# Order of work in two chunked recurrences, and where chunk 0's inputs are loaded

### What does this kernel compute?

```python
def hgrn2_chunk(S, inp):                      # state "a"
    q, k, v, logf = inp
    b = jnp.cumsum(logf, axis=1)
    decay = jnp.exp(jnp.where(incl[None, :, :, None, None], b[:, :, None] - b[:, None, :], -jnp.inf))
    attn = jnp.einsum('bthk,bshk,btshk->bhts', q, k, decay)
    o = jnp.einsum('bthk,bhkv->bthv', q * jnp.exp(b), S) + jnp.einsum('bhts,bshv->bthv', attn, v)
    b_end = b[:, -1:]
    S_new = jnp.exp(b_end[:, 0])[..., None] * S + jnp.einsum('bshk,bshv->bhkv', k * jnp.exp(b_end - b), v)
    return S_new, o

def gdn_chunk(S, inp):                        # state "g"
    q, k, v, beta, g = inp
    G = jnp.cumsum(g, axis=1).transpose(0, 2, 1)
    ratio = jnp.exp(jnp.where(incl, G[..., :, None] - G[..., None, :], -jnp.inf))
    L = jnp.where(strict, beta[..., :, None] * ratio * jnp.einsum('bhtk,bhsk->bhts', k, k), 0.0)
    sol = lax.linalg.triangular_solve(jnp.eye(C, dtype=L.dtype) + L, rhs,
                                      left_side=True, lower=True, unit_diagonal=True)
    u0, w = sol[..., :GD_DV], sol[..., GD_DV:]
    u = u0 - jnp.einsum('bhtk,bhkv->bhtv', w, S)
    attn = jnp.einsum('bhtk,bhsk->bhts', q, k) * ratio
    o = jnp.exp(G)[..., None] * jnp.einsum('bhtk,bhkv->bhtv', q, S) + jnp.einsum('bhts,bhsv->bhtv', attn, u)
    S_new = jnp.exp(G_end)[..., None] * S + jnp.einsum('bhsk,bhsv->bhkv', k * jnp.exp(G_end - G)[..., None], u)
    return S_new, o.transpose(0, 2, 1, 3)
```

### What was edited?

TensorE's filler work moves behind the spreads at most levels; VectorE and ScalarE are reordered to match. Chunk 0's keys, gates (Gb, Bb), decays (b_a) and decayed keys' source (k_a) get buffers in a tile `room` that lives through the whole mixer, and the last projection block loads them before it ends. The by-tokens block's staging tile shrinks from 4 to 3 slots, and the merge stage uses `room` for half of its gate tile.

```diff
@@ stage_by_tokens @@
-                    if c >= 4:
-                        act.wait_ge(stored, 16 * (c - 3))
-                    act.activation(st[:, c % 4, :], K.ps[:, c % 6, :], ACT.Copy).then_inc(out, 1)
+                    if c >= 3:
+                        act.wait_ge(stored, 16 * (c - 2))
+                    act.activation(st[:, c % 3, :], K.ps[:, c % 6, :], ACT.Copy).then_inc(out, 1)
...
@@ stage_conv_qkv, sync @@
+                sync.wait_ge(g_stored, 32)
+                for r, name in ((1, "Bb"), (0, "Gb")):
+                    sync.dma_start(K.early[name][:].rearrange("p h t -> p (h t)"),
+                                   K.scr["g_rows"][r:r + 1, 0:HEADS * P].to_broadcast([P, HEADS * P])).then_inc(early, 16)
+                sync.wait_ge(stored, 16 * n_norm)
+                for name, src in (("k_g", "gk"), ("b_a", "b_a"), ("k_a", "k_a")):
+                    sync.dma_start(K.early[name][:], K.scr[src].rearrange("(h p) t -> p h t", p=P)[:, :, 0:P]
+                                   ).then_inc(early, 16)
+                sync.wait_ge(early, 5 * 16)
...
@@ stage_recurrences, sync @@
                 def load_front(c):
+                    if c == 0:
+                        sync.dma_start(v_g[:], by_channels("gv", 0)).then_inc(in_vg0, 16)
+                        return
...
-                load_keys(0)
                 load_front(0)
-                load_decayed(0)
-                load_values(0)
                 load_keys(1)
                 load_decayed(1)
                 load_front(1)
+                load_values(0)
                 load_keys(2)
...
@@ scalar, chunk c @@
                         exp_to_end(c)
+                        keys(n)
                         exp_level(n, 1)
                     rectangle(c, 6)
+                    if more:
+                        values(n)
+                        exp_level(n, 2)
                     if t:
                         out_of("oa", t, oT[:, 0:HEADS, before], 3, "oa_out")
-                    if more:
-                        keys(n)
-                        values(n)
-                        exp_level(n, 2)
                     rectangle(c, 7)
...
@@ vector, chunk c @@
                     product(c, 2)
+                    if c >= 2:
+                        state_a(c - 2)
                     exponents(c, 4)
                     if t:
                         right_side(t)
+                    update_x(c, 2)
                     mask(c, 1)
-                    update_x(c, 2)
...
                         triangle(n)
-                        queries(n)
                     update_x(c, 5)
                     if more:
+                        queries(n)
                         masked_ratio(n)
...
                     product(c, 6)
-                    if more:
-                        exponents(n, 1)
                     state_g(t)
                     if more:
                         attention(n)
                     update_x(c, 6)
                     if more:
+                        exponents(n, 1)
                         exponents(n, 2)
...
                         first_x(n)
+                    update_y(c, 7)
+                    if more:
                         exponents(n, 3)
                         diagonal(n)
-                    update_y(c, 7)
-                    state_a(t)
+                state_a(LAST_CHUNK - 1)
...
@@ tensor, chunk c @@
                     a_level(c, 2)
+                    turn_decayed(t)
                     if t:
                         right_side(t)
-                    turn_decayed(t)
                     spread_x(c, 2)
                     spread_y(c, 2)
 
                     product(c, 3)
                     a_level(c, 3)
-                    solved(t)
                     spread_x(c, 3)
                     spread_y(c, 3)
+                    solved(t)
 
                     product(c, 4)
                     a_level(c, 4)
-                    if t:
-                        out_g(t)
                     if more:
                         k_by_k(n)
                     spread_x(c, 4)
                     spread_y(c, 4)
+                    if t:
+                        out_g(t)
 
                     product(c, 5)
                     a_level(c, 5)
+                    spread_x(c, 5)
+                    spread_y(c, 5)
                     state_g(t)
                     if more:
                         k_by_q(n)
-                    spread_x(c, 5)
-                    spread_y(c, 5)
 
                     product(c, 6)
                     a_level(c, 6)
+                    if more:
+                        turn_k(n)
+                    spread_x(c, 6)
+                    spread_y(c, 6)
+                    if more:
+                        turn_v(n)
                     if t:
                         out_a(t)
-                    if more:
-                        turn_k(n)
-                        turn_v(n)
-                    spread_x(c, 6)
-                    spread_y(c, 6)
 
                     product(c, 7)
                     a_level(c, 7)
                     if more:
                         turn_m(n)
                         a_level(n, 0)
-                    state_a(t)
                     spread_x(c, 7)
                     spread_y(c, 7)
+                    state_a(t)
                     if more:
                         a_level(n, 1)
```

More of the change, by code:

```diff
@@ L1142, in stage_by_tokens @@
         rounded, split = semaphores(nc, K, "bt_w_rounded", "bt_w_split")
-        st = ctx.enter_context(nc.sbuf_tensor("bt_st", [P, 4, HW], FP32))
+        st = ctx.enter_context(nc.sbuf_tensor("bt_st", [P, 3, HW], FP32))
         a_log = ctx.enter_context(nc.sbuf_tensor("bt_a_log", [P, HEADS], FP32))
@@ L1245, in _ @@
                     gp.wait_ge(out, c + 1)
-                    gp.dma_start(K.scr["v_a"][c * P:(c + 1) * P, :], st[:, c % 4, :]).then_inc(stored, 16)
+                    gp.dma_start(K.scr["v_a"][c * P:(c + 1) * P, :], st[:, c % 3, :]).then_inc(stored, 16)
                     gp.wait_ge(stored, 16 * (c + 1))
@@ L1269, in stage_conv_qkv @@
         inv_in = semaphores(nc, K, "cv_inv_in0", "cv_inv_in1")
-        chosen, = semaphores(nc, K, "cv_chosen")
+        chosen, early = semaphores(nc, K, "cv_chosen", "cv_early")
         N_COL = N_CHUNK * HEADS
@@ L1590, in stage_recurrences @@
     TIMES = dict(
-        in_f=(48, 64), in_v=(16, 16),
+        in_f=(0, 64), in_v=(16, 16),
         kk=(1, 1), kq=(0, 1), tk=(1, 1), tv=(1, 1), tm=(1, 1), p=(3, 6), dx=(2, 5), dy=(3, 6), alev=(0, 8),
@@ L1600, in stage_recurrences @@
         ev = {n: semaphores(nc, K, f"rc_{n}")[0] for n in TIMES}
+        in_vg0, = semaphores(nc, K, "rc_in_vg0")
         in_a = semaphores(nc, K, "rc_in_a0", "rc_in_a1")
@@ L1608, in buf @@
             return ctx.enter_context(nc.sbuf_tensor(f"rc_{name}", shape, FP32))
-        q_g, v_g, Gb, Bb, v_a = [buf(n) for n in ("q_g", "v_g", "Gb", "Bb", "v_a")]
-        k_g3 = buf("k_g", 3)
-        q_a2, k_a2, b_a2 = [buf(n, 2) for n in ("q_a", "k_a", "b_a")]
+        q_g, v_g, v_a = [buf(n) for n in ("q_g", "v_g", "v_a")]
+        Gb, Bb = K.early["Gb"], K.early["Bb"]
+        k_g3 = [K.early["k_g"], buf("k_g1"), buf("k_g2")]
+        k_a2, b_a2 = [K.early["k_a"], buf("k_a1")], [K.early["b_a"], buf("b_a1")]
+        q_a2 = [buf("q_a0"), buf("q_a1")]
         kb, rT, M1, Rs, us, eG = [buf(n) for n in ("kb", "rT", "M1", "Rs", "us", "eG")]
@@ L1669, in wait_in_a @@
         def wait_in_a(eng, c):
-            eng.wait_ge(in_a[c % 2], 48 * (c // 2) + (32 if c % 2 == 0 else 48))
+            if c:
+                eng.wait_ge(in_a[c % 2], 48 * ((c + 1) // 2))
         def wait_in_kg(eng, c):
-            eng.wait_ge(in_kg[c % 3], 16 * (c // 3) + 16)
+            if c:
+                eng.wait_ge(in_kg[c % 3], 16 * ((c + 2) // 3))
         def step_of(c, lev):
@@ L1702, in load_front @@
                     sync.dma_start(v_g[:], by_channels("gv", c)).then_inc(ev["in_f"], 16)
[L1703 to L1706, removed]
+                    wait(sync, "kq", c - 1)
+                    wait(sync, "qe", c - 1)
+                    sync.dma_start(q_g[:], by_channels("gq", c)).then_inc(ev["in_f"], 16)
                 def load_decayed(c):
@@ L1717, in load_decayed @@
                     for x, n in ((b_a2, "b_a"), (k_a2, "k_a"), (q_a2, "q_a")):
-                        if c or n != "q_a":
-                            sync.dma_start(x[:, c % 2], by_channels(n, c)).then_inc(in_a[c % 2], 16)
+                        sync.dma_start(x[c % 2][:], by_channels(n, c)).then_inc(in_a[c % 2], 16)
                 def load_keys(c):
@@ L1724, in load_keys @@
                             wait(sync, name, c - 3)
-                    sync.dma_start(k_g3[:, c % 3], by_channels("gk", c)).then_inc(in_kg[c % 3], 16)
+                    sync.dma_start(k_g3[c % 3][:], by_channels("gk", c)).then_inc(in_kg[c % 3], 16)
                 def load_values(c):
@@ L1763, in kq @@
```

(53 more changed lines are left out.)

### What does the profiler show before the change?

How to read it: one execution, slowest core, us unless ns; L and a number is a source line. 1 busy time by engine, 2 the same in 40 slices (tenths; PEclk the granted TensorE clock), 3 DMA queues, 4 the chain that set the end, 5 groups by cost and what they waited for, 6 DMA issues and landing times. The chain is left out here.

```text
span 3163.0 us, 39084 instructions
## 1 busy us (share of the span) xinstructions
PE 2786.1 (88%) x15781; PEld 2304.6 (73%) x15781; DVE 1532.2 (48%) x1580; ACT 1125.1 (36%) x1294; POOL 638.0 (20%) x553
## 2 busy tenths in 40 slices
PE   6997979999989995999879978887898299999993
PEld 5885848888868772888668967875777188888882
DVE  5998142222223325000031648775232488989886
ACT  5113031111112223221122533333112278787773
POOL 1000142222100003322101226556220201010102
PEclk9998999999999997999989989998998599999996
DMA  3111093122134411332131342221421399999995
GB/s 109 47 34 27 27 370 99 62 80 73 53 115 144 140 60 41 106 96 90 65 105 51 108 136 77 74 59 61 143 70 62 150 382 413 418 410 418 412 414 228
DMA packets 253532, 476.51 MB, mean 151 GB/s; under 512 B 16273, under 2 KB 178497, under 8 KB 228049
## 3 DMA queue, kind: packets, MB, share of 16 engines
q1 hardware_dynamic: 223296, 365.05, 32.6%
q0 software_dynamic: 21328, 78.48, 6.2%
q10 hardware_dynamic: 8769, 31.10, 2.4%
HBM read 382.99 MB, written 91.59 MB: 150 GB/s over the span
## 5 line engine op out<-in xcount | busy, mean ns | idle before, releaser
L3097 DVE TENSOR_TENSOR ex_w_lo<-xT,ex_w_hi 128x2048 fp32r<-128x2048 f32 x132 | 302.2, 2289 | 61.9 <-ACT ex_w_hi L3037 57.4
L3037 ACT ACTIVATE ex_w_hi<-xT 128x2048 fp32r<-128x2048 f32 x132 | 252.8, 1915 | 103.1 <-PE ps L104 58.1
L102 PE MATMUL ps<-hT_hi,ff_w_hi 128*128 128x512 f32 x704 | 276.4, 393 | 14.5 <-POOL hT_lo L218 14.5
L104 PE MATMUL ps<-hT_hi,ff_w_lo 128*128 128x512 f32 x704 | 274.9, 390 | 0.0
L103 PE MATMUL ps<-hT_lo,ff_w_hi 128*128 128x512 f32 x704 | 274.9, 390 | 0.0
L102 PE MATMUL ps<-ex_w_hi,ex_X_hi 128*128 128x512 f32 x528 | 210.9, 400 | 7.1 <-DVE ex_X_lo L3102 7.1
L104 PE MATMUL ps<-ex_w_hi,ex_X_lo 128*128 128x512 f32 x528 | 207.8, 394 | 0.0
L103 PE MATMUL ps<-ex_w_lo,ex_X_hi 128*128 128x512 f32 x528 | 207.1, 392 | 0.0
L102 PE MATMUL ps<-hT_hi,ga_w_hi 128*128 128x512 f32 x448 | 176.7, 394 | 2.9 <-POOL hT_lo L218 2.9
L103 PE MATMUL ps<-hT_lo,ga_w_hi 128*128 128x512 f32 x448 | 176.0, 393 | 0.0
L104 PE MATMUL ps<-hT_hi,ga_w_lo 128*128 128x512 f32 x448 | 175.7, 392 | 0.0
(11 more groups left out here) (473 smaller groups left out, 6597.2 us busy)
## 6 DMA issues: line engine op xcount, KB each, us to landing
xT<-in_w_up_dram SPq DMA_DIRECT2D x66, 1024.0 KB, 9.2
ex_raw<-in_w_gate_dram SPq DMA_DIRECT2D x64, 1024.0 KB, 8.9
xT<-in_w_down_dram SPq DMA_DIRECT2D x64, 1024.0 KB, 9.6
scr_y<-ff_zero POOLq DMA_DIRECT2D x1, 24576.0 KB, 77.5
dn_w<-in_w_down_dram SPq DMA_DIRECT2D x44, 512.0 KB, 3.4
scr_y<-ex_yo POOLq DMA_DIRECT2D x33, 512.0 KB, 8.5
ga_w<-in_w_in_dram SPq DMA_DIRECT2D x28, 512.0 KB, 3.9
ff_w<-in_w_gate_dram SPq DMA_DIRECT2D x22, 512.0 KB, 4.0
```

The source lines that it names most:

```text
L102: pe.matmul(out, w_hi, x_hi, start=start, stop=False)
L104: return pe.matmul(out, w_lo, x_hi, start=False, stop=stop)
L3037: act.activation(w.hi[:, n % PART, :], raw[n % RAW], ACT.Copy).then_inc(rounded, 1)
L3097: dve.tensor_tensor(w.lo[:, n % PART, :], raw[n % RAW], w.hi[:, n % PART, :], ALU.subtract).then_inc(split, 1)
```

### How fast was the old version?

| | before |
|---|---|
| median of 3 runs, us | 3164.66 (3162.84 to 3167.59) |
| profiled execution, its own time, us | 3164.79 |
| its span in the profile, us | 3163.0 |
| TensorE (PE) busy | 2786.1 us, 88% of the span |
| VectorE (DVE) busy | 1532.2 us, 48% |
| ScalarE (ACT) busy | 1125.1 us, 36% |
| GpSimd (POOL) busy | 638.0 us, 20% |
| granted TensorE clock, mean | 0.939 of full speed |

### What did the forecast say?

The recurrences' chain alternating between TensorE and VectorE was taken as the bound. Seven chunks at 4.0 us (28) plus 6 at the start make 34 us, less about 2 for new waits: 3133 us, 3117 to 3151 in 8 of 10 cases.

### Faster or slower?

The edit saved 0.94% of the run time.

| | before | after |
|---|---|---|
| median of 4 runs each, us | 3163.75 (3158.88 to 3167.59) | 3132.70 (3130.07 to 3140.12) |
| profiled execution, its own time, us | 3164.79 | 3132.95 |
| its span, us | 3163.0 | 3131.2 |
| TensorE busy | 2786.1 us (88%) | 2774.4 us (89%) |
| VectorE busy | 1532.2 us (48%) | 1540.9 us (49%) |

The ratio after to before is 0.9906, 95% interval 0.9885 to 0.9928: 31 us less. TensorE is busy 12 us less for the same 15,781 matmuls, the first sign that part of the gain is clock.

What follows compares the result with a forecast made beforehand.

Steps and rivals of the forecast that it cites:

- The main cause: Level 6: putting the spreads ahead of turn_v and out_a, which waits for rc_Sg, wins up to 5.8 us a chunk.
- standing still: Level 6, TensorE: the new order should take away most of the 2.8 us wait.
- the clock behind it: After the level-6 hole: much of the 3.0 us lost by 6.8 us of filler at clock 0.56 is won back.
- The size for the chunks, 28 us: Recurrences: seven chunks gain 4.0 us each, 28 us.
- VectorE's limit: Each chunk: VectorE's 24.65 us of work plus short hand-overs should stop a chunk near 28.5 us.
- the moves at levels 3 to 5: Levels 3 to 5 of a chunk: the moves are worth about nothing.
- The swap of waits: Levels 3 to 5: a wait before the spread is exchanged for one before the next product.
- The start: Start of the recurrences: early inputs move the chain to the first chunk up by up to 8.4 us; 6 counted.
- chunk 1's scaled keys: Start: chunk 1's loads, landed at about 1897.9, may become what the chain waits for, so 6 us counted.
- The way to end slower: Level 3: scaled_keys waits for later front loads, fillers delay products; 4 us a chunk more than won, 3175 us; slower 0.03.
- the 2 us kept back for new waits: Sum for the recurrences: about 2 us taken off the 34 us gain for new waits.

### Why the prediction came out right, and where its steps did not

**The main cause** is the order at level 6 of the matrix inverse. Before, TensorE had out_a in front of the spreads that VectorE was waiting for, and out_a itself waited up to 3.0 us for the state rc_Sg. In the kernel's code the reason is that out_a writes the PSUM bank from which VectorE updates rc_Sg. The new order of level 6 alone, in the kernel before, took it from 3163.01 to 3132.05 us, as much as the whole change (3132.70); the whole change without it took 3161.42. The prediction named this cause and its two halves, standing still and the clock behind it. Both are shown: with ten useless matmuls in the hole and no instruction moved, the granted clock behind it was 1.00 in place of 0.56 (2.4 GHz throughout, where before most of it was at 1.2), a chunk fell by 2.2 us and the kernel by 11.2; the new order won another 2.2 us a chunk over that, at the same clock. The prediction had up to 2.8 us a chunk for the wait and 3.0 for the clock, 5.8 together, and counted 4.0; 4.4 were won. New orders for TensorE, VectorE and ScalarE came together at level 6, and no run tells what one of them alone would win; nor did any run keep the old order and give out_a another bank.

The Trainium skill, page "TensorE: Matmul & The Clock Gate", section "What's actually happening", says that a gate sets the array's clock by how busy it has recently been. By that rule filling the hole should have kept the clock up even though nothing useful was computed; the run with the ten matmuls agrees, at 1.00.

**The size for the chunks, 28 us, was too high, and the step that failed is VectorE's limit.** The prediction put a chunk near 28.5 us, from 24.65 us of VectorE's work plus short hand-overs. Measured were 29.88 us in the changed kernel; the chunks and the tail won 24.4 us. The 24.65 came from a window that cut the chunk 1.2 us short; from diagonal to diagonal (the instruction that opens each chunk's work on VectorE) it is 25.8. And it isn't a constant: in the changed kernel the same instructions took 27.4 us, because some of them now run beside GpSimd's. rc_qe, moved behind the update of rc_X at level 5, went from 0.68 to 1.65 us. With level 6 alone reordered VectorE took 25.45 us in a chunk, and a chunk 28.87 in the mean, near what was forecast.

The Trainium skill, page "GPSIMD Engine Reference", section "Specifications", says that GpSimd's SBUF interfaces are shared with VectorE, with contention for VectorE's instructions with two SBUF inputs. The traces agree: rc_qe, with two SBUF inputs, took 0.68 or 1.65 us by its neighbour, while the diagonal's product rc_A, with one input in PSUM, took 0.68 us although GpSimd's rc_qeb (1.47 us) had begun 0.24 us before it.

**That the moves at levels 3 to 5 are worth about nothing** missed, and it hid two effects of opposite sign; the moves at levels 2 and 7 were given no price at all. With two VectorE steps alone put back to their old places in the changed kernel (queries, which writes rc_qe, at level 5, and update_y, the last update of rc_Y, at level 7) it took 3121.84 us, 11 to 14 us less. That is 7.3 us less than with only the early loads and the new level 6 (3129.11 us), so the remaining moves do win. The swap of waits that the prediction described is in the traces, but it is not even: from the kernel with level 6 alone to the changed one, over 1905 to 2140 us, VectorE's waits for the spreads before rc_X fell from 15.5 to 1.4 us and those for the product before rc_Pm rose from 2.4 to 9.8. By the trace the loss comes at levels 5 and 7 (0.8 and 1.1 us a chunk), where VectorE's instructions meet GpSimd's; neither of the two steps was put back alone.

**The start was right.** Six us were counted for having chunk 0's inputs loaded early; the early loads alone won 5.2 us by the times, and in the changed kernel's trace the first diagonal came 5.6 us sooner after the block's start. That 5.6 is one draw: it came after 22.75 to 25.5 us in the five kernels with the early loads and after 27.5 to 32.5 in the three without. What stops it from winning the full 8.4 us was also named: chunk 1's scaled keys waited 1.39 us for a load. A second reason wasn't, and by the trace alone: TensorE's granted clock is 0.50 (1.2 GHz) from 1878 to 1890 us of the changed kernel, so the 9.5 us of work done there go at half speed.

**The way to end slower** was that scaled_keys, a step of VectorE at level 3, would wait for the loads of keys and gates as they come later. It didn't happen: VectorE waited for no load in the changed kernel's chunks. The 3175 us put on it do not follow from its terms either: seven chunks at 4 us are 28 us on top of 3164.66, about 3187 with the 6 us of the start taken off.

**The total, 3133 us against 3132.70, is closer than its terms, and that is luck.** What the prediction explained, level 6 and the start, won 36.2 us when tried by itself (34 were counted); what it did not foresee, 11 to 14 us lost by two moves and 7 won by the rest, took back 4 to 7. The recurrences won 29.95 us in the profiled pair, where 32 were forecast. 28 us for the chunks and the tail were 24.4, 6 for the start were 5.6, and the 2 us kept back for new waits are in these 24.4. What closed the gap, 1.85 us, lies outside the recurrences, in stages that differ from execution to execution (the block started anywhere from 1877.6 to 1881.8 us over eight kernels).

### What carries over to other kernels?

When two engines alternate in a chain, put into each engine's order first what the other waits for, then the filler; and price a hole in TensorE's work at its length plus what the clock loses behind it (here 2.2 us each a chunk, for a hole of 3.0 us). Before moving a VectorE instruction with both inputs in SBUF, look at what GpSimd is doing at that moment: the same instruction may cost more than twice as much. A change of many moves should be tried in parts even when its total meets the forecast, as here: two moves cost 11 to 14 us, about a quarter to a third of the 43 us that the others won.

### What did the runs show of the hardware that was not expected?

- Ten useless matmuls (2.5 us) in a hole of 3.0 us made the kernel 11.2 us faster, and the 56 matmul records behind it took 4.1 us in place of 6.8.
- Of two overlapping instructions of VectorE and GpSimd, each with its inputs in SBUF, the one that started second took the delay: rc_qe and rc_M took 1.65 and 1.27 us in one order, 0.68 and 1.65 in the other. VectorE's rc_A, with one input in PSUM, took 0.68 us beside GpSimd's rc_qeb.
- With the same code up to that point, the first diagonal came 22.75 us after the block's start in one kernel's execution and 24.9 in another's, where the clock rose later (0.99 against 0.57 in the ten us from 1890).
